# Reordering of vector, scalar and matmul work at eight seams of a one-core three-block network kernel

**Trace summary.** The page is one execution under the profiler, slowest core; times in us unless marked ns, Lnnn a source line. Parts: engine busy times, 40 slices in busy tenths (PEclk is TensorE's granted clock), DMA queues, the critical chain, the costliest instruction groups (busy, mean ns, idle before and its releaser), DMA issues.

```text
span 3362.3 us, 61353 instructions
## 1 busy us (share of the span) xinstructions
PE 3238.4 (96%) x19666; PEld 2847.8 (85%) x19666; DVE 2313.4 (69%) x4737; ACT 1873.7 (56%) x3496; POOL 390.9 (12%) x518
## 2 busy tenths in 40 slices
PE   7899999999989999999999989999999999989999
PEld 7789987998978898889888878888789888878887
DVE  4666665665989645675888896666746888896665
ACT  4653355444624545555666695555655666785554
POOL 0200020000000000001333350000001333330000
PEclk9999999999999999999999999999999999999999
DMA  6245553555546452545555505555535555416554
GB/s 227 69 157 183 186 173 108 199 183 179 173 133 201 151 182 79 180 137 177 186 184 185 187 1 187 193 193 193 169 104 182 184 184 187 138 33 206 193 193 150
DMA packets 149257, 547.16 MB, mean 163 GB/s; under 512 B 16650, under 2 KB 16698, under 8 KB 148608
## 3 DMA queue, kind: packets, MB, share of 16 engines
q1 hardware_dynamic: 143136, 521.21, 45.8%
q0 software_dynamic: 5984, 24.08, 2.1%
HBM read 542.01 MB, written 3.20 MB: 162 GB/s over the span
## 4 chain that ended last, share of the span: by engine, by line
PE 62%; issue 20%; DVE 7%; ACT 6%; POOL 4%; POOLq 0%; ACTq 0%; DMA 0%; DVEq 0%
PE bank L554 18%; PE bank L556 17%; PE bank L555 17%; POOL parts L3963 4%; ACT first_hot_gated L4102 2%; DVE ring_low L486 2%; PE bank L1278 1%; PE bank L2248 1%; PE bank L636 1%; ACT ring_high L480 1%; PE bank L4021 1%; PE bank L1426 1%; DVE acc L2320 1%; PE bank L2449 1%; PE bank L1415 1%
## 5 line engine op out<-in xcount | busy, mean ns | idle before, releaser
L486 DVE TENSOR_TENSOR ring_low<-ring,ring_high 128x1024 fp32r<-128x1024 f32 x943 | 1144.1, 1222 | 472.9 <-ACT ring_high L480 468.1
L480 ACT ACTIVATE ring_high<-ring 128x1024 fp32r<-128x1024 f32 x943 | 981.0, 1051 | 106.6 <-PE bank L556 84.5
L3998 PE MATMUL bank<-h_feat,ring_high 128*128 128x512 f32 x2048 | 723.9, 399 | 0.0
L554 PE MATMUL bank<-h_feat,ring_high 128*128 128x256 f32 x1984 | 572.7, 289 | 19.0 <-DVE ring_low L486 14.9
L3999 PE MATMUL bank<-h_feat,ring_low 128*128 128x256 f32 x2048 | 575.3, 281 | 0.0
L555 PE MATMUL bank<-h_feat,ring_low 128*128 128x256 f32 x1984 | 565.4, 285 | 0.0
L556 PE MATMUL bank<-h_feat,ring_high 128*128 128x256 f32 x1984 | 565.4, 285 | 0.0
L554 PE MATMUL bank<-ring_low,hid_high 128*128 128x512 f32 x1280 | 499.5, 390 | 5.2 <-DVE hid_low L4250 3.6
L556 PE MATMUL bank<-ring_high,hid_high 128*128 128x512 f32 x1280 | 499.5, 390 | 0.0
L555 PE MATMUL bank<-ring_high,hid_low 128*128 128x512 f32 x1280 | 499.3, 390 | 0.0
L3998 PEld LDWEIGHTS bank<-h_feat,ring_high 128*128 128x128 f32 x2048 | 385.0, 188 | 96.1
(11 more groups left out here) (562 smaller groups left out, 4232.7 us busy)
## 6 DMA issues: line engine op xcount, KB each, us to landing
ring<-stream SPq DMA_DIRECT2D x994, 512.0 KB, 3.3
row<-rows POOLq DMA_DIRECT2D x15, 512.0 KB, 5.5
bias_c<-bias_by_distance POOLq DMA_DIRECT2D x1, 3072.0 KB, 21.2
x_kept<-x_tok POOLq DMA_DIRECT2D x2, 1024.0 KB, 5.9
x_tok<-x_kept POOLq DMA_DIRECT2D x2, 1024.0 KB, 6.0
bias_a<-bias_by_distance POOLq DMA_DIRECT2D x1, 1536.0 KB, 15.7
x_tok<-x POOLq DMA_DIRECT2D x1, 1024.0 KB, 5.6
mem<-mem POOLq DMA_DIRECT2D x1, 1024.0 KB, 10.3
```

Source lines behind the costliest of these rows:

```text
L480: A.activation(self.high[:, g % HIGH, :], self.ring[:, g % RING, :], ACT.Copy).then_inc(self.rounded, 1)
L486: V.tensor_tensor(self.low[:, g % RING, :], self.ring[:, g % RING, :], self.high[:, g % HIGH, :].bitcast(F32), ALU.subtract).then_inc(self ...
L554: T.matmul(out, lh, rl, start=start, stop=False, **kw)
L3998: T.matmul(out[:, :], wh[:, at], c.ht_both[:, :, n, :], start=n == 0, stop=False, skip_group_check=True)
```

**Timings so far.**

- time, median of 3: 3365.03 us (3364.28 to 3365.14)
- the profiled execution: 3364.09 us, span 3362.3 us
- TensorE matmuls (PE): 3238.4 us busy, 96% of the span
- TensorE weight loads (PEld, overlapped): 2847.8 us, 85%
- VectorE (DVE): 2313.4 us, 69%
- ScalarE (ACT): 1873.7 us, 56%
- GpSimd (POOL): 390.9 us, 12%
- mean granted TensorE clock: 0.992 of full

**Reference program.**

```python
# first block, even mixer: two attentions, the second weighs its second map by -lambda
lam = exp(sum(lf[0]*lf[1])) - exp(sum(lf[2]*lf[3])) + lam_init
a = p[:, :, 0] - lam * p[:, :, 1]
# second block: three branches, each merged through a sigmoid gate and a 1024x1024 product
#   A: mLSTM heads -> per-head normalisation -> sigmoid(ao) and silu(az) gates
#   B: depthwise convolution -> layernorm -> silu -> times silu(bz)
#   C: sparse attention with gates cg, times silu(cz)
merged = sum(sigmoid(mg_b) * (y_b @ w_branch_b) for b in (A, B, C))
# third block, twice: expert layer (16384 experts, 16 picked for each head)
s1, i1 = top_k(s[..., 0, :], 16);  s2, i2 = top_k(s[..., 1, :], 16)
top_s, top_c = top_k(s1[..., :, None] + s2[..., None, :], 16)
g = softmax(top_s)
out = sum_k g_k * gelu(x . down[idx_k]) * up[idx_k]
```

**Modification.** It moves work; the matmuls and weights stay the same, apart from warming matmuls on the identity (`spare`), whose count before the turn of the keys goes from 14 to 9 + 6.

1. mLSTM: the statistics of head h-1 are taken ahead of the output of head h, instead of all eight after the last head; the splits of the next gate's tiles move from ahead of the statistics to behind, into the turned output's loop.
2. Conformer: tiles 4 to 6 of the next projection are rounded and split between the steps of the layernorm's silu. The projection of the gate of merge 1 uses all eight banks and has its tiles rounded through the eighth ahead of its sigmoids.
3. Every merge's branch product waits for the parts of its input one by one.
4. Sparse attention: the sum of high and low input parts (`h`) that the gate projection reads is made earlier; its bias row has a buffer of its own. The sigmoids of merge 2's gates move behind the split of the branch's output.
5. First block: the lambdas are made ahead of the value projection of the second attention instead of behind it. Warming matmuls of an attention go to bank 3 and come ahead of its first wait.
6. Expert layers: the index keys are turned and copied by VectorE while ScalarE makes the exponent; only the gate key is turned after the softmax, and copied by ScalarE. The table of numbers is made by GpSimd instead of ScalarE.

```diff
@@ -1251,12 +1251,15 @@
                 self.pe_values(T, step - self.VALUE, values)
 
     def pe_scores(self, T, u, scores):
+        if u == 0 and self.spare:
+            if self.before[3]:
+                T.wait_ge(*self.before[3])
+            self.c.spare(T, 3, self.spare)
         if u >= 3:
             T.wait_ge(*self.taken(u - 3))
         elif self.before[u]:
             T.wait_ge(*self.before[u])
         if u == 0:
-            self.c.spare(T, 0, self.spare)
             for w in self.ready:
                 T.wait_ge(*w)
         for t in range(NT):
@@ -1818,12 +1821,12 @@
         A.wait_ge(*c.done(self.g_uv))
         for j in range(4):
             A.activation(self.o_feat[:, j, :], c.ps[j][:, 0:S], ACT.Copy).then_inc(self.oa_made.sem, 1)
+        A.wait_ge(*self.lam_read.end())
+        A.activation(self.lam[:, 2:4], self.lam[:, 0:2], ACT.Exp).then_inc(self.lam_exp.sem, 1)
         self.w_vb.round_ahead(A)
         self.memory.act(A, c.work)
         for t, at, ps in self.w_vb.on_act(A):
             A.activation(self.vb[:, t, at:at + 512], ps, ACT.Copy).then_inc(self.w_vb.out.sem, 1)
-        A.wait_ge(*self.lam_read.end())
-        A.activation(self.lam[:, 2:4], self.lam[:, 0:2], ACT.Exp).then_inc(self.lam_exp.sem, 1)
         self.attn_b.act(A)
         A.wait_ge(*self.attn_b.end())
         self.hrms.act(A, view(self.ob, 0, [[P, 4], [512, NT], [1, P]]))
@@ -1876,21 +1879,19 @@
         V.tensor_scalar(self.sel[:, :, :], self.top_work[:, :, :], -2e38, OFF, ALU.is_gt, ALU.mult).then_inc(self.selected.sem, 1)
         self.attn_a.dve(V)
         c.split_through(V, self.g_uv + AHEAD)
-        self.w_vb.split_ahead(V)
-        self.memory.dve(V)
-
         V.wait_ge(*self.r_lam.end())
         V.wait_ge(*self.oa_made.end())
         for i in range(2):
             V.tensor_tensor_reduce(self.jk[:, 64 * i:64 * i + 64], c.row[:, 128 * i:128 * i + 64],
                                    c.row[:, 128 * i + 64:128 * i + 128], 1.0, 0.0, ALU.mult, ALU.add,
                                    self.lam[:, i:i + 1]).then_inc(self.lam_read.sem, 1)
+        self.w_vb.split_ahead(V)
         V.wait_ge(*self.lam_exp.end())
         V.tensor_tensor(self.lam[:, 4:5], self.lam[:, 3:4], self.lam[:, 2:3], ALU.subtract).then_inc(*v.tick())
         V.wait_ge(*v.last())
         V.tensor_scalar(self.lam[:, 5:6], self.lam[:, 4:5], -LAM_INIT, None, ALU.add).then_inc(*v.tick())
-
         V.wait_ge(*v.last())
+        self.memory.dve(V)
 
         def take(V, h, bank):
             V.tensor_copy(self.ob[:, :, h * P:(h + 1) * P],
@@ -2705,7 +2706,6 @@
             A.activation(self.sT[b][:, :, :].rearrange("p t s -> p (t s)"), c.ps[4 + b][:, :],
                          ACT.Copy).then_inc(self.copied.sem, 1)
             A.activation(self.den[:, h, 2:4], self.den[:, h, 0:2], ACT.Abs).then_inc(self.abs.sem, 1)
-        c.round_through(A, self.g_ao.proj.g + 1)
         A.wait_ge(*self.var.end())
         A.activation(self.rs[:, :], self.rs[:, :], ACT.Sqrt).then_inc(self.root.sem, 1)
         c.round_through(A, self.g_ao.proj.g + 3)
@@ -2785,17 +2785,21 @@
         for h in range(4):
             conv.dve(V, 3)
             weigh(h)
+        def moments(h):
+
+            V.wait_ge(*self.out.at(h))
+            for i in (2 * h, 2 * h + 1):
+                V.bn_stats(self.st6[:, i, :], self.hr[:, i % 2, h * S:(h + 1) * S]).then_inc(*v.tick())
+            V.wait_ge(*v.last())
+            for i in (2 * h, 2 * h + 1):
+                V.bn_aggr(self.mv[:, i, :], self.st6[:, i, :]).then_inc(*v.tick())
+
         for h in range(4):
             conv.dve(V, 3)
+            if h:
+                moments(h - 1)
             out(h)
-
-        c.split_through(V, self.g_ao.proj.g + 1)
-        V.wait_ge(*self.out.end())
-        for i in range(8):
-            x = self.hr[:, i % 2, (i // 2) * S:(i // 2 + 1) * S]
-            V.bn_stats(self.st6[:, i, :], x).then_inc(*v.tick())
-            V.wait_ge(*v.last())
-            V.bn_aggr(self.mv[:, i, :], self.st6[:, i, :]).then_inc(*v.tick())
+        moments(3)
         V.wait_ge(*v.last())
         V.tensor_scalar(self.rs[:, :], self.mv[:, :, 1], NORM_EPS, None, ALU.add).then_inc(self.var.sem, 1)
         V.wait_ge(*self.root.end())
@@ -2806,9 +2810,11 @@
             V.tensor_scalar(x, x, self.mv[:, i, 0:1], self.rs[:, i:i + 1], ALU.subtract,
                             ALU.mult).then_inc(self.normed.sem, 1)
         mn = col(c, "mnorm", 0, 8)
+        for j, ps in self.t_y.each(V):
+            if j == 4:
+                c.split_through(V, self.g_ao.proj.g + 1)
+            V.tensor_scalar(self.y[:, j, :], ps, mn[:, j:j + 1], None, ALU.mult).then_inc(self.t_y.out.sem, 1)
         c.split_through(V, self.g_ao.proj.g + 3)
-        for j, ps in self.t_y.each(V):
-            V.tensor_scalar(self.y[:, j, :], ps, mn[:, j:j + 1], None, ALU.mult).then_inc(self.t_y.out.sem, 1)
         V.wait_ge(*self.t_y.out.end())
         self.g_ao.dve(V, conv)
         c.split_through(V, self.g_az.proj.g + 1)
@@ -2819,19 +2825,20 @@
 class Merge:
 
 
-    def __init__(self, c, b, y, merged, h_ready, y_ready, sg=None, sg_ready=None, comp=None):
-
-        self.c, self.b, self.merged = c, b, merged
+    def __init__(self, c, b, y, merged, h_ready, y_ready, sg=None, sg_ready=None, comp=None, late=None):
+
+
+        self.c, self.b, self.merged, self.late = c, b, merged, late
         top = c.top
         self.sg = sg if sg is not None else c.room("sig_mg", [P, KT, S])
         self.ys = c.pair("split", KT)
         self.split = Split(c, KT, self.ys, lambda j: y[:, j, :], y_ready)
         self.comp, banks = comp, (0, 1, 2) if comp else (0, 1, 2, 3)
-        self.p_mg = Proj(c, KT, c.ht, h_ready, banks=banks) if sg is None else None
+        self.p_mg = Proj(c, KT, c.ht, h_ready, banks=range(BANKS) if b == 1 else banks) if sg is None else None
         if comp:
             comp.more(3)
         self.sg_ready = sg_ready or self.p_mg.out.at
-        self.p_w = Proj(c, KT, self.ys, self.split.low.end(), by="dve", banks=banks)
+        self.p_w = Proj(c, KT, self.ys, self.split.low.at, by="dve", banks=banks)
         self.merged_to = c.span("merged", KT if b else 0)
         c.top = top
 
@@ -2849,7 +2856,12 @@
 
     def act(self, A):
         self.split.act(A)
+        if self.late:
+            self.c.round_through(A, self.p_w.g + 3)
+            self.late(A)
         if self.p_mg:
+            if self.b == 1:
+                self.c.round_through(A, self.p_mg.g + 7)
             func_of(self.p_mg, A, ACT.Sigmoid, col(self.c, "bin_mg", 8 * self.b, 8), lambda j: self.sg[:, j, :])
         if self.comp:
             self.c.round_through(A, self.p_w.g + 3)
@@ -2863,6 +2875,8 @@
         if self.comp:
             c.split_through(V, self.p_mg.g + 1)
         self.split.dve(V)
+        if self.b == 1:
+            c.split_through(V, self.p_mg.g + 7)
         if self.p_mg and conv:
             split_with(self.p_mg, V, conv)
         if self.comp:
@@ -2926,10 +2940,14 @@
         c.round_through(A, self.next_tile + 3)
         A.wait_ge(*self.var.end())
         A.activation(self.rs[:, :], self.rs[:, :], ACT.Sqrt).then_inc(self.root.sem, 1)
+        c.round_through(A, self.next_tile + 4)
         for j in range(KT):
+            if j == 4:
+                c.round_through(A, self.next_tile + 5)
             A.wait_ge(*self.scaled.at(j))
             A.activation(self.y[:, j, :], acc[:, j, :], ACT.Silu, scale=col(c, "lng", j),
                          bias=col(c, "lnb", j)).then_inc(self.silu.sem, 1)
+        c.round_through(A, self.next_tile + 6)
 
     def dve(self, V):
         c, v, acc, conv = self.c, self.c.v, self.start.acc, self.start.conv
@@ -2948,9 +2966,13 @@
         V.wait_ge(*v.last())
         for j in range(KT):
             V.tensor_tensor(acc[:, j, :], acc[:, j, :], self.rs[:, :], ALU.mult).then_inc(self.scaled.sem, 1)
+        c.split_through(V, self.next_tile + 4)
         for j in range(KT):
+            if j == 4:
+                c.split_through(V, self.next_tile + 5)
             V.wait_ge(*self.silu.at(j))
             V.tensor_tensor(self.y[:, j, :], self.y[:, j, :], self.sz[:, j, :], ALU.mult).then_inc(self.out.sem, 1)
+        c.split_through(V, self.next_tile + 6)
 
 
 class Nsa:
@@ -2981,8 +3003,7 @@
         self.h = c.room("h", [P, KT, S])
         self.joined = c.span("joined", 1)
         self.p_cg = Narrow(c, self.h, self.joined.end(), by="dve")
-        self.r_cg = RowLoad(c, "bin_cg")
-        c.row_free = self.p_cg.out.end()
+        self.cg_row, self.l_cg = c.room("cg_row", [P, P]), c.landing()
         self.gates_made = c.span("cmp_gates", 1)
 
         self.sc, self.st = c.room("cmp_p", [P, 16, 16]), c.room("cmp_stat", [P, 2, 16])
@@ -3088,6 +3109,8 @@
                     A.activation(self.sg[:, i, :], ps, ACT.Identity, bias=bias[:, i:i + 1]).then_inc(p.out.sem, 1)
 
         self.attn.act(A, between=between)
+
+    def act_sigmoid(self, A):
```

(39 more changed lines are left out.)

**Forecast.** TensorE, busy for 96% of the span, was taken to bound the kernel, so only idle gaps and the slower clock around them could be won. Idle 14 + clock 5 + keys 2 + lambdas 2 = 23 us gave 3342 us, range 3333 to 3353.

**Effect.** Faster: a run takes 0.74% less time than it did.

| | before | after |
|---|---|---|
| time, median | 3365.09 us (3364.28 to 3366.46) | 3340.68 us (3340.48 to 3341.86) |
| ratio to before | 1 | 0.9926, 95% interval 0.9914 to 0.9939 |
| profiled execution, span | 3364.09 us, 3362.3 us | 3340.88 us, 3339.0 us |
| TensorE matmuls busy | 3238.4 us | 3237.2 us |
| not busy (span less busy) | 123.9 us | 101.8 us |

The change makes the kernel 24.4 us faster (3365.09 - 3340.68). Over the whole span TensorE's busy time hardly moved; what shrank is the time in which it stood idle. First the engines' line of the page after.

The account below looks back on a forecast made before the run.

Parts of the forecast that it names:

- The idle time at the four seams: Heads 6.6, conformer 4.6, sparse gates 3.0 and merge 2 4.9 us without matmuls: 19 us together, about 14 expected to go.
- The clock behind the gaps: Lowered clock grants around the same four gaps lost 12 us, an upper bound; 5 us expected back.
- The statistics between the heads: mLSTM heads: added statistics may make VectorE about 3 us late for the last head's output, already counted in the terms.
- The lambdas and the keys: Lambdas' short chain between the attentions: 2 us, an estimate; index keys copied ahead of the gates in two expert layers: 2 us.
- The way to a slower kernel: Rounding and splitting inside layernorm and heads' normalisation wait, chains grow, clock stays low: about 3372 us; slower by over 0.2%: 0.02.
- The number table: Expert layers, part of the way to a slower kernel: the moved table makes the first one-hot late; no separate size.
- The 3372 us of that way: Whole time expected if the chains grow by as much as the gaps shrink and the clock stays low.

**Why the prediction was right.**

The forecast was 3342 us, 23 us less than before, with a range of 3333 to 3353 us; the kernel runs in 3340.68 us, 24.4 us less.

**The main cause.** TensorE bounds this kernel, and at four seams of the second block it stood idle while VectorE and ScalarE finished a short chain. The reordering took those waits away. With the whole second block put back, and the rest of the change left in, the ratio to the kernel before was 0.9994 (0.9978 to 1.0011), where the full change has 0.9926. Between the first head's output and the last merged part the profiled stretch went from 384.5 back to 408.6 us. With the full change TensorE's idle time in that stretch fell by 16.8 us, from 26.3 to 9.5, and the time of its 2850 matmul records by 6.7 us. The heads, the conformer with merge 1, and the waits at merge 2, each put back alone, brought back 6.8, 6.4 and 4.1 us of it. The seam of the sparse gates (4.8 us) and the later sigmoids were put back only together with the whole block.

**The idle time at the four seams.** The forecast took 14 of the 19 us. The gap ahead of the turned heads went from 6.6 to 0.2 us, the one behind the conformer from 4.6 us to none, the one for the gates' input sum from 3.0 us to none, and the one at merge 2 from 4.9 to 0.9 us. That is 18.0 us, less a new wait of 1.6 us for a head's output, of which 0.4 us was there before: about 17. The term was 3 us short. It left 5 us standing, for the last head's statistics and for merge 2's first split; what stands is 0.2 us and the new wait at the heads, and 0.9 us at merge 2, where all parts but the last are rounded before the attention's last output is made.

**The clock behind the gaps.** The forecast took back 5 of at most 12 us. The four steps in the lead are 7.1, 6.1, 4.8 and 5.4 us, 23.4 us together, so 6.6 us are more than the waits, and the matmuls of the stretch took 6.7 us less. So this term was 1.7 us short. That it is the clock was shown in two runs. With every merge's product waiting for its whole input again, the wait at merge 2 was 2.4 us longer but the stretch 4.1 us, as the granted clock fell from 1.00 to 0.84 over 22 us. With 48 warming matmuls filling the heads' gap in the kernel before, the granted clock behind it was 1.00 instead of 0.94 and the matmuls there took 57.6 instead of 60.3 us. The Trainium skill (TensorE: Matmul & The Clock Gate, Part 1) states that the gate knows only two rates, half and full; the traces agree: a turn of the heads takes 0.42 us where the granted clock is 0.50 (before, 974.2 to 980 us) and 0.27 us where it is 1.00 (after, 969.9 to 974 us), a pair of wide scores 1.22 or 0.70.

**The statistics between the heads.** The forecast had VectorE about 3 us late for the last head, and it is: its outputs now spread over 10.5 us (954.4 to 964.9) instead of 7.5. From there to the first turn it takes 5.0 us (to 969.9) instead of 13.2, since neither the split of a weight tile nor the statistics of the three earlier heads stand in between. The products behind gain 1.9 us (60.2 instead of 62.1 us). The 8.2 us won there, less the 3.0 us, plus the 1.9 us, are the seam's 7.1 us; with the statistics put back behind the last head, alone, the stretch grew by 6.8 us.

**The lambdas and the keys.** Put at 2 us each. The lambdas gave 1.0 us at the end of the mixer (the wait for the second attention's statistics fell from 1.9 to 0.5 us). The two expert layers gave 1.6 and 1.4 us: over both, the waits for the keys fell from 4.1 to 2.3 us and those for the first gated products from 4.4 to 3.3 us. Neither was put back alone; these are steps in the lead, and each is as small as one fall of the clock.

**What the forecast left out.** The moved warming matmuls of the latent attention were taken as free. They cost 2.5 us in the profiled execution: run ahead of a wait of 1.3 us instead of behind it, they no longer cover the slow clock that followed in four of five executions. With them alone put back, the stretch shrank from 56.7 to 54.3 us. Another 1.9 us of lead was lost ahead of the heads, 1.5 of them at 883 us, where both kernels do the same work, yet only the changed one fell to half clock. So waits, clock and keys came out 3, 1.7 and 1 us above the forecast, the lambdas 1 us below, and the two losses took 4.4 us. That these nearly cancel is luck: the total was forecast better than its parts.

**The way to a slower kernel** was that rounding and splitting of later tiles inside the short chains would wait for TensorE and lengthen them. In the conformer they run within the silu, and TensorE is busy for all 14 us behind it; with them taken out again its 4.6 us wait came back and the stretch grew by 6.4 us. The number table, which GpSimd now makes, was feared to come late for the first one-hot: in the first expert layer it is done at 1910.5 us, and the first one-hot starts at 1912.5 us. The 3372 us of that way was not worked out of rows.

**What to carry to other kernels.**

Where one engine is busy for 96% of the span, list its waits by what released them, and look in the programs of the helping engines for work that stands ahead of the release without need: statistics that could have been taken earlier, a weight tile that is not yet due, an activation for a later stage. Count each gap as its idle time plus a share of the slow clock behind it (here 17 us of waits came with 6.7 us more of matmul time). Put warming matmuls behind the last wait, next to the work that they warm for: here that gave 54.2 to 54.3 us in three executions, against 52.0 to 59.8 us in five with a wait of 1.3 us in between. Size them from their own records.

**What the runs showed of the hardware.**

- The same code with the same activity can meet a slow clock in one execution and not in another. At 883 us of the changed kernel the 256-column matmuls take 0.41 us, in the kernel before 0.28 us. Of the kernels with only one part put back, that of the heads and that of the merges' waits met the same fall, while that of the conformer, whose program is the same up to there, kept a clock of 1.00. The Trainium skill (TensorE: Matmul & The Clock Gate, Part 1) says that the warm-up is run-variable since the phase of the gate's window differs from run to run, which fits, though no run here shows the phase. One such fall cost 1.5 us, so a difference of 1 or 2 us in total time cannot be laid to an edit without the trace.
- A warming matmul of 128 columns in full precision shows as two records, and costs 0.23 us at full clock (10.98 us for 48). Five of them took 1.38 us at full clock and 2.50 us at half.
- A wait as short as 1.3 us of TensorE, behind 2.4 us of warming matmuls at full clock, was followed by half clock for the scores in four of five executions, and not in the fifth.
- Turning the heads is a transposition, and it follows the granted clock like other matmuls: 0.42 us in the kernel before at a grant of 0.50, 0.27 us after at 1.00.
